# Seven-product FFN: two of the four weight sums of each matrix from VectorE to GpSimd, with the tail of each pair reordered

## The diff under test

Four edits. (1) `sum_first` runs on GpSimd: for the next pair its four instructions stand between low part 1 and low part 2 (new function `pool_operands`). (2) On VectorE they are gone, and the low part of hidden tile c=2 moves behind tile c=3. (3) On ScalarE prod 2 moves ahead of split 5, and silu 3 ahead of high parts 0 to 3. (4) At the start of an FFN the high parts 0 to 2 of pair 1 go ahead of the activation sums' base (ahead of `act_gate_up` in the first FFN), 3 to 5 ahead of t2, and VectorE's `sum_second` and `sum_fourth` of pair 1 ahead of the low parts of t3 and n4. Pair 1 is written out ahead of the loop in place of pair 9 behind it.

```diff
-    def sum_first(dve, i, it, pair, m, kind):
+    def sum_first(pool, i, it, pair, m, kind):
...
-            nc.vector.tensor_tensor(s3_of[m], raw_half(i, pair, m, 0, 0), raw_half(i, pair, m, 1, 0), ALU.subtract).then_inc(s_first, 1)
+            nc.gpsimd.tensor_tensor(s3_of[m], raw_half(i, pair, m, 0, 0), raw_half(i, pair, m, 1, 0), ALU.subtract).then_inc(s_first, 1)
...
-            nc.vector.tensor_tensor(raw_half(i, pair, m, 1, 0), raw_half(i, pair, m, 1, 0), raw_half(i, pair, m, 1, 1), ALU.add).then_inc(s_first, 1)
+            nc.gpsimd.tensor_tensor(raw_half(i, pair, m, 1, 0), raw_half(i, pair, m, 1, 0), raw_half(i, pair, m, 1, 1), ALU.add).then_inc(s_first, 1)
...
         act_silu(act, i, it, pair, 2)
+        act_prod(act, i, it, pair, 2)
         split_hi(act, u0 + 1, 2, it)
+        act_silu(act, i, it, pair, 3)
         after(0)
         after(1)
-        act_prod(act, i, it, pair, 2)
-        act_silu(act, i, it, pair, 3)
         after(2)
         after(3)
         act_prod(act, i, it, pair, 3)
...
+        if i == 0:
+            for j in range(3):
+                o(j)
         act_gate_up(act, i, 0)
         if i == 2:
             split_hi(act, u0 + 1, 2)
+        if i:
+            for j in range(3):
+                o(j)
         act_base(act, i)
-        for j in range(3):
-            o(j)
         act_turn(act, i, "t1")
         act_gate_up(act, i, 1)
-        act_turn(act, i, "t2")
         for j in range(3, 6):
             o(j)
+        act_turn(act, i, "t2")
...
         if follows:
-            for j in range(6):
-                operand_lo(pool, i, it, pair + 1, j)
+            pool_operands(pool, i, it, pair + 1)
+
+    def pool_operands(pool, i, it, pair):
+        for m in range(2):
+            operand_lo(pool, i, it, pair, m)
+        for m in range(2):
+            sum_first(pool, i, it, pair, m, "s3")
+            sum_first(pool, i, it, pair, m, "s1")
+        for j in range(2, 6):
+            operand_lo(pool, i, it, pair, j)
...
-            dve_product(dve, i, it, pair, c, c % 2, (2 * pair + f) % 4, h)
+            dve_product(dve, i, it, pair, c, c % 2, (2 * pair + f) % 4, h, c < 2)
...
-        for m in range(2):
-            for kind in ("s3", "s1"):
-                sum_first(dve, i, None, 1, m, kind)
-        for name in ("t3", "n4"):
-            for k in range(QUARTER):
-                turn_lo(dve, i, name, k)
 
         def pair_step(it, pair, follows):
             for m in range(2):
                 sum_second(dve, i, it, pair, m)
+            if pair == 1:
+                for k in range(QUARTER):
+                    turn_lo(dve, i, "t3", k)
             for m in range(2):
                 sum_fourth(dve, i, it, pair, m)
+            if pair == 1:
+                for k in range(QUARTER):
+                    turn_lo(dve, i, "n4", k)
             for c in range(3):
                 dve_tile(dve, i, it, pair, c)
-            if follows:
-                for kind in ("s3", "s1"):
-                    sum_first(dve, i, it, pair + 1, 0, kind)
             dve_tile(dve, i, it, pair, 3)
+            dve_prod_lo(dve, i, it, pair, 2, 0, (2 * pair + 1) % 4, 0)
...
-                if follows and q in (8, 11):
-                    sum_first(dve, i, it, pair + 1, 1, {8: "s3", 11: "s1"}[q])
```

More of the change, by code:

```diff
@@ L455, in operand_lo @@
                                 ALU.subtract).then_inc(s_lo, 1)
-    def sum_first(dve, i, it, pair, m, kind):
+    def sum_first(pool, i, it, pair, m, kind):
         if kind == "s3":
             for f in range(2):
-                wait_landed(dve, i, pair, m, f, it)
+                wait_landed(pool, i, pair, m, f, it)
             if pair > 1:
-                dve.wait_ge(s_lo, at(it, 28, OPERANDS * i + OPS * (pair - 2) + 8 + m + 1))
+                pool.wait_ge(s_lo, at(it, 28, OPERANDS * i + OPS * (pair - 2) + 8 + m + 1))
             else:
-                dve.wait_ge(*ring_before(i, RING))
-            nc.vector.tensor_tensor(s3_of[m], raw_half(i, pair, m, 0, 0), raw_half(i, pair, m, 1, 0), ALU.subtract).then_inc(s_first, 1)
+                pool.wait_ge(*ring_before(i, RING))
+            nc.gpsimd.tensor_tensor(s3_of[m], raw_half(i, pair, m, 0, 0), raw_half(i, pair, m, 1, 0), ALU.subtract).then_inc(s_first, 1)
         else:
-            nc.vector.tensor_tensor(raw_half(i, pair, m, 1, 0), raw_half(i, pair, m, 1, 0), raw_half(i, pair, m, 1, 1), ALU.add).then_inc(s_first, 1)
+            nc.gpsimd.tensor_tensor(raw_half(i, pair, m, 1, 0), raw_half(i, pair, m, 1, 0), raw_half(i, pair, m, 1, 1), ALU.add).then_inc(s_first, 1)
     def sum_second(dve, i, it, pair, m):
@@ L859, in act_ffn @@
             split_hi(act, u0 + 1, 2)
+        if i:
+            for j in range(3):
+                o(j)
         act_base(act, i)
-        for j in range(3):
-            o(j)
         act_turn(act, i, "t1")
         act_gate_up(act, i, 1)
-        act_turn(act, i, "t2")
         for j in range(3, 6):
             o(j)
+        act_turn(act, i, "t2")
         act_turn(act, i, "t3")
         act_turn(act, i, "n4")
+        act_pair(act, i, None, 1)
         with act.Fori(0, FFN_LOOPS - 1) as it:
             for cc in range(2):
-                act_pair(act, i, it, 1 + cc)
-        act_pair(act, i, None, PAIRS - 2)
+                act_pair(act, i, it, 2 + cc)
         act_pair(act, i, None, PAIRS - 1, False)
@@ L892, in pool_ffn @@
             split_lo(pool, u0 + 1, j)
-        for j in range(6):
-            operand_lo(pool, i, None, 1, j)
+        pool_operands(pool, i, None, 1)
+        pool_pair(pool, i, None, 1)
         with pool.Fori(0, FFN_LOOPS - 1) as it:
             for cc in range(2):
-                pool_pair(pool, i, it, 1 + cc)
-        pool_pair(pool, i, None, PAIRS - 2)
+                pool_pair(pool, i, it, 2 + cc)
         pool_pair(pool, i, None, PAIRS - 1, False)
@@ L947, in dve_unmixed, with dve_product @@
             nc.vector.tensor_tensor(t, source, rstd[:, half(h)], ALU.mult).then_inc((gate_out, up_out)[m], 1)
-    def dve_product(dve, i, it, pair, c, slot, fs, h):
+    def dve_product(dve, i, it, pair, c, slot, fs, h, low=True):
         n = at(it, 8, PRODS * i + 4 * pair + c + 1)
@@ L953, in dve_product @@
         nc.vector.tensor_tensor(ut[:, slot, :], gt[:, slot, :], ut[:, slot, :], ALU.mult).then_inc(prod_done, 1)
-        dve_prod_lo(dve, i, it, pair, c, slot, fs, h)
+        if low:
+            dve_prod_lo(dve, i, it, pair, c, slot, fs, h)
     def dve_prod_lo(dve, i, it, pair, c, slot, fs, h):
@@ L1068, in pair_step @@
                     dve_prod_lo(dve, i, it, pair, 3, 1, (2 * pair) % 4, 1)
-                if follows and q in (8, 11):
-                    sum_first(dve, i, it, pair + 1, 1, {8: "s3", 11: "s1"}[q])
+        pair_step(None, 1, True)
         with dve.Fori(0, FFN_LOOPS - 1) as it:
             for cc in range(2):
-                pair_step(it, 1 + cc, True)
-        pair_step(None, PAIRS - 2, True)
+                pair_step(it, 2 + cc, True)
         pair_step(None, PAIRS - 1, False)
```

## The program it belongs to

```
def swiglu(x, w_gate, w_up, w_down):
    return (jax.nn.silu(x @ w_gate) * (x @ w_up)) @ w_down
x = x + 0.5 * swiglu(rms_norm(x, g), w_gate, w_up, w_down)      # x: (640, 1024); w_gate, w_up: (1024, 2816); w_down: (2816, 1024)
```

## Baseline

| | |
|---|---|
| median of 3 runs | 2753.3 us (2748.0 to 2754.15) |
| the profiled execution | 2742.31 us, its span 2740.4 us |
| mean granted TensorE clock | 0.944 of full |
| TensorE (PE) busy | 2424.3 us, 88% |
| VectorE (DVE) busy | 1678.5 us, 61% |
| GpSimd (POOL) busy | 1261.9 us, 46% |
| ScalarE (ACT) busy | 1044.6 us, 38% |

### Profiler output for the unedited kernel

One profiled execution on the slowest core, in us unless ns is written; L12 is line 12 of the kernel. 1 busy time (PEld: TensorE's weight loads), 2 busy tenths in 40 slices (PEclk: granted clock), 3 DMA queues, 4 the chain that ended last, 5 costly groups with the idle time before them and its releaser, 6 DMA issues.

```text
span 2740.4 us, 45039 instructions
## 1 busy us (share of the span) xinstructions
PE 2424.3 (88%) x15488; PEld 2294.0 (84%) x15488; DVE 1678.5 (61%) x3066; ACT 1044.6 (38%) x2225; POOL 1261.9 (46%) x992
## 2 busy tenths in 40 slices
PE   6889898999999979898989798989899988989887
PEld 6889898987667879898989798989886878989886
DVE  7665656755364575656566756565655486666566
ACT  5333333432264333233335333333346343333333
POOL 1545455543122345454545454545455235555543
PEclk9999999999999989999999899999999999999998
DMA  3212122344241212121222121212323102121211
GB/s 119 79 60 77 61 70 68 96 163 147 87 145 62 62 47 82 57 77 61 77 77 81 47 77 61 77 61 73 104 97 105 43 31 93 46 92 46 91 47 54
DMA packets 72763, 212.20 MB, mean 77 GB/s; under 512 B 7696, under 2 KB 22064, under 8 KB 71760
## 3 DMA queue, kind: packets, MB, share of 16 engines
q1 hardware_dynamic: 72656, 210.86, 22.9%
HBM read 192.53 MB, written 18.30 MB: 77 GB/s over the span
## 4 chain that ended last, share of the span: by engine, by line
issue 35%; PE 29%; POOL 20%; DVE 9%; ACT 3%; DMA 2%; SPq 1%; POOLq 0%; DVEq 0%; ACTq 0%
POOL wa L454 15%; PE psb L492 4%; PE psb L493 4%; PE psb L494 4%; POOL wb L415 4%; PE psa L492 3%; PE psa L493 3%; PE psa L494 3%; DMA raw<-in_w 1%; PE psb L1393 1%; PE psa L1529 1%; DVE split L613 1%; PE psa L1362 1%; PE psb L1548 1%; PE psb L1536 1%
## 5 line engine op out<-in xcount | busy, mean ns | idle before, releaser
L454 POOL TENSOR_TENSOR wa<-raw,wa 128x512 fp32r<-128x512 f32 x480 | 660.1, 1393 | 636.1 <-ACT wa L449 634.7
L492 PE MATMUL psb<-acts,wb 128*128 128x320 f32 x1440 | 486.3, 338 | 203.5 <-DVE xs L1010 203.4
L492 PE MATMUL psa<-split,wa 128*128 128x320 f32 (+1 forms) x1440 | 454.9, 316 | 50.3 <-DVE work L926 25.6
L492 PEld LDWEIGHTS psb<-acts,wb 128*128 128x128 f32 x1440 | 300.1, 208 | 217.9 <-DVE xs L1010 217.6
L1010 DVE SCALAR_TENSOR_TENSOR xs<-psb,xs 128x320 f32<-128x320 f32 x720 | 342.9, 485 | 219.9 <-PE psb L494 219.9
L493 PE MATMUL psb<-acts,wb 128*128 128x320 f32 x1440 | 475.2, 330 | 0.0
L494 PE MATMUL psb<-acts,wb 128*128 128x320 f32 x1440 | 473.6, 329 | 0.0
L449 ACT ACTIVATE wa<-raw 128x512 fp32r<-128x512 f32 x480 | 290.8, 622 | 420.9 <-DVE raw L468 334.5
L493 PE MATMUL psa<-split,wa 128*128 128x320 f32 (+1 forms) x1424 | 445.8, 313 | 0.0
L494 PE MATMUL psa<-split,wa 128*128 128x320 f32 (+1 forms) x1424 | 445.5, 313 | 0.0
L415 POOL TENSOR_TENSOR wb<-raw,wb 128x1024 fp32r<-128x1024 f32 (+1 forms) x99 | 234.7, 2371 | 413.7 <-ACT wb L407 386.3
(11 more groups left out here) (269 smaller groups left out, 4879.4 us busy)
## 6 DMA issues: line engine op xcount, KB each, us to landing
raw<-in_w SPq DMA_DIRECT2D x310, 512.0 KB, 4.2
park<-xs SPq DMA_DIRECT2D x2, 2560.0 KB, 8.1
work<-in_c_latT SPq DMA_DIRECT2D x8, 512.0 KB, 3.8
work<-in_c_lat SPq DMA_DIRECT2D x8, 512.0 KB, 3.7
xs<-park SPq DMA_DIRECT2D x1, 2560.0 KB, 12.7
xs<-park SPq DMA_DIRECT2D x2, 1280.0 KB, 5.6
y_out<-xs SPq DMA_DIRECT2D x8, 320.0 KB, 3.4
work<-v_park SPq DMA_DIRECT2D x8, 256.0 KB, 2.9
```

Source lines behind the costliest of these rows:

```text
L454: nc.gpsimd.tensor_tensor(ring_lo[:, r, :], operand(i, pair, KINDS[j // 2], j % 2), ring_hi[:, r, :].bitcast(F32), ALU.subtract).then_inc( ...
L492: nc.tensor.matmul(ps, w[0], xx[1], start=first, stop=False, skip_group_check=more)
```

## Timing with the edit

Run time went down by 8.0%.

The changed kernel takes 2531.8 us (median of 4 runs, 2528.3 to 2540.0); the kernel before takes 2753.7 beside it. The ratio is 0.920, 95% interval 0.918 to 0.923: 8% faster. The forecast was 2545 with a range of 2505 to 2620. The profiled executions are 2742.31 and 2532.00 us, 210.3 us apart; the sum of the prediction (-208) was made against these. The medians are 222 us apart: the 11 us between profile and median of the kernel before have no like in the kernel after.

A forecast was written before the change was run, and what follows sets the result against it. TensorE's down stage waiting for VectorE's addition to x, with low clock behind, bounds the kernel. -212 (middle pairs) - 2 (last pairs) + 6 (FFN starts) = -208: 2742.31 becomes 2534, plus 11 to the median: 2545, range 2505 to 2620.

The forecast's parts named there:

- What bounds: TensorE's down stage waits for VectorE's addition to x, then runs at low clock: 7.65 us lost per middle pair.
- The chain of lateness: VectorE waits 2.94 us for ScalarE's high copy, then low part, s3 and s1 precede the first addition, ending at 9.1.
- The port: A VectorE instruction with two SBUF operands waits for the GpSimd instruction under way and gets in before the next.
- The race of 0.06 us: VectorE's low part of c=2 against GpSimd's down piece 5: TensorE 2.4 us late if GpSimd wins, 1.1 if VectorE.
- Taking the middle: 1.75 us of stall counted per middle pair, between both port outcomes, so a gain of 5.9 us, 36 times: 212.
- The sums' price: Each s3 or s1 sum on GpSimd takes 1.3 to 1.5 us, bounds 0.6 and 2.4; TensorE's low parts stay covered.
- rival 4: GpSimd's low part 2 comes late behind the sums, TensorE waits at product 2, kernel slower; chance 0.02.
- Rival 3: GpSimd keeps the port through its run, TensorE's q=5 is 14 us late, 300 us slower, 3050; chance 0.02.
- The clock: With no idle gap over 1.7 us in a down stage, TensorE stays at 2.4 GHz; no clock loss counted.
- Rival 1: TensorE drops to 1.2 GHz even behind the short stall, 1.7 us for each of 36 pairs: 2606; chance 0.10.
- The start of each FFN: Product 1 starts later beside GpSimd's run, the wait before product 6 goes: 1.4 us lost, four times, 6 us.
- The total: 212 us gained in middle pairs, 2 in last pairs, 6 lost at FFN starts: -208 us on the profiled execution.

The follow-up runs named there:

- experiment 5: The changed kernel with product c=3 behind the addition of output tile 2 and its low part behind tile 4 on VectorE: 2486.5 us, ratio 0.906.
- experiment 1: The kernel before with only ScalarE's and VectorE's new order in the pairs, sums still on VectorE: 2605.6 us, ratio 0.949.
- experiment 2: The kernel before with only s3 and s1 of pairs 2 to 10 moved to GpSimd, orders as before: 2703.8 us, ratio 0.983.
- the second quick start: Changed pairs, old FFN start, product c=3 later, plus rstd multiplications, s2, high part 3 and snapshots 2 to 5 earlier at each start: 2473.9 us, ratio 0.899.
- experiment 6: The changed kernel with GpSimd's low parts of down pieces 4 and 5 each made in two instructions of 512 columns: 2553.6 us, ratio 0.930.
- experiment 3: The changed kernel's pairs with the start of each FFN as in the kernel before: 2509.2 us, ratio 0.914.

## Review

### Why the prediction was right

**What bounds.** Right. The wait for L1010 and the low clock behind it were 7.65 us a pair; experiment 5 reaches the period of 38.72 that was counted from.

**The chain of lateness.** Right, and in two parts, as said: the high copy behind a transfer, then two sums. Experiments 1 and 2 take one away each and land at 5.8 and 8.1 us for the first addition. The gain is more than the sum of both.

**The port.** Right for VectorE in every form tried: its instruction with two SBUF operands waits for one GpSimd instruction, and one with a PSUM operand doesn't (L1022 beside a busy GpSimd: 0.40 us apart in the rows above, and none of the 720 took over 0.49 us). The page SBUF — State Buffer of the Trainium skill ("SBUF: two separate sides") agrees, with 2.31 us for L1076 here; it holds for VectorE as the first comer as well, GpSimd's 2.75 in place of 2.40. For GpSimd the wait can be longer than one instruction, which the prediction didn't ask: 7.22 us in the second quick start. The race of 0.06 us that was left open goes to VectorE, in all 36 middle pairs; the other outcome was seen in experiment 6, tile 0 at 4.5. Taking the middle cost the forecast 1.75 - 1.16 = 0.6 us a pair: 36 x 6.49 = 234 us in place of 212.

**The sums' price.** 1.28 to 1.32 us, forecast 1.3 to 1.5; TensorE waited for no low part in a middle pair, so rival 4 was far off. Rival 3 (GpSimd keeps the port) is excluded by the same rows. The page Perfetto Trace Analysis of the Trainium skill ("Optimizing Scalar/DVE Operations"), which doubts such a move, is right in part: by experiment 2 the move alone gave 1.0 us of the 7.65, and at the start of the FFN it lost.

**The clock.** Right: the granted clock is 1.00 in all 40 down stages, behind gaps of 0.88 to 0.91 us. Rival 1 didn't occur.

**The start of each FFN: the step that was wrong.** "The last goes", the wait before product 6. It went, and a longer one came before product 8. The "6 us" lost in all were 25 by the trace (23.3 of them in the starts themselves; 22.6 by experiment 3). The rows after:

```profile
913.67 0.64 PE L492 MATMUL psa<-split,wa 128*128 128x320 f32 x1 [7.42 <-DVE work L937]
...
941.49 0.64 PE L492 MATMUL psa<-work_r,wa 128*128 128x320 f32 x1 [7.79 <-ACT work L795]
```

The first was foreseen (twelve activation sums beside seven GpSimd instructions, 4.5 us later; measured 7.73 - 3.35 = 4.4). The other 3.5 us, for `turn_second` beside low parts 3 to 5, didn't come: those low parts started at 921.46, behind it, and product 1 at 919.71 is 4.4 us later than before and not 8. The second wait wasn't foreseen. VectorE's low parts of t2 and t3 and the s4 sums had taken 1.69, 2.80 and 1.28 us in the kernel before, mostly beside an idle GpSimd. Now they stand beside its low parts and take 3.84, 4.98 and 3.44 us. So tile c=0 comes later, and ScalarE's snapshot 2, on which product 8 waits, is queued behind silu 0 and prod 0 of that tile:

```profile
922.81 3.84 DVE L1017 TENSOR_TENSOR spare_r<-spare,spare_r 128x320 fp32r<-128x320 f32 x4 [1.43 <-ACT spare_r L787]
...
927.78 4.98 DVE L1017 TENSOR_TENSOR work_r<-work,spare_r 128x320 fp32r<-128x320 f32 x4
932.69 3.44 DVE L480 TENSOR_TENSOR raw<-raw 128x512 f32<-128x512 f32 x2
```

```profile
938.97 0.47 ACT L800 ACTIVATE work<-work 128x320 f32<-128x320 f32 x1 [8.56 <-DVE work L958]
...
941.02 0.42 ACT L795 ACTIVATE work<-psa 128x320 f32<-128x320 f32 x1
```

Four such instructions (L1017) take 1.7 us alone, here 3.8 and 5.0. The prediction had asked of each operand when it is there, not what product 8 needs besides.

**The total.** -212 - 2 + 6 = -208 was forecast, -235 + 25 = -210 came: two errors of some 20 us that cancel. The 2545 is nearer than its terms deserve. The other 11 us to the measured median are the distance of the profile from the median before, which was carried over and doesn't hold for the kernel after.

### What to carry to other kernels

When two engines share a port, ask of each instruction of the slower path which operand kinds it has, and put those that did not wait here (one operand in PSUM) ahead of the first that does: that reordering was worth 45 us, with no work moved. Where two instructions reach the port within some hundredths of a microsecond, work both outcomes out; a seemingly harmless speed-up elsewhere can flip them (experiment 6). GpSimd can be held off by a run of VectorE instructions and not by one alone (7.22 us in place of 1.27 here), so ask also who waits for GpSimd. Look at the start of a pipeline apart from its steady state: the same move that hides behind TensorE in the loop can stand on the path where no cover exists yet.

### What the runs showed of the hardware

In experiment 1 the clock fell behind 15 of the 33 gaps of 2.14 to 2.24 us in TensorE's down stages and not behind the others. Here are two down stages with nearly the same gap: TensorE's first instruction behind each, then three windows, the first over the low stretch and the other two over the stages:

```profile
266.72 0.41 PE L492 MATMUL psb<-acts,wb 128*128 128x320 f32 x1 [2.15 <-DVE xs L1011]
```

```profile
308.88 0.42 PE L492 MATMUL psb<-acts,wb 128*128 128x320 f32 x1 [2.24 <-DVE xs L1011]
```

```profile
308.90:312.60 3.70, 3.70 (x15) 3.70 (x16) 3.12 (x6) 2.18 (x5) 3.70 (x3) 0.55 0.31 113
263.50:278.40 14.90, 12.09 (x81) 11.56 (x80) 12.78 (x22) 4.07 (x8) 9.83 (x7) 1.00 0.11 35
305.70:321.10 15.40, 13.16 (x80) 12.90 (x79) 12.32 (x22) 4.07 (x8) 9.75 (x7) 0.89 0.10 34
```

The first stage stays at 1.00 (2.4 GHz), with a second short gap behind the first; the other has 3.7 us at 0.55, mostly at the 1.2 GHz level, and takes 18.30 us against 17.59. The kernel before has four gaps of 1.92 us at full clock, from which the prediction reasoned that short gaps are free; for gaps over 2 us that is not safe.
